# Which operand TensorE holds still: weight blocks instead of activations in a hybrid decoder layer

## The chip, the cores and the metric

The kernel runs on the 8 cores of one Trainium2 chip, as one program. Each core computes its own 72 output rows (64 prompt tokens and the 8 tokens of one sample) and streams all the weights. Nothing is exchanged between the cores. The metric is the device time of the slowest core in microseconds (us).

## The reference, cut to what matters

One layer of a hybrid decoder, all in fp32. The sizes: D_MODEL 2048, D_FF 8192, 8 query heads and 2 key-value heads of 128, a recurrent width of 1024, 512 prompt tokens with 16 meta tokens before them, and 8 samples of 8 tokens.

```python
u = rmsnorm(h, norm_mix_g)
q, k, v, xr, gr = split(u @ w_in)            # 1024 | 256 | 256 | 1024 | 1024 columns
attn = sink_attention(q, k, v)               # window of 128, sinks, relative bias
hr = rg_lru(causal_conv(xr))                 # scan over all tokens
rec = hr * gelu(gr)
h = h + concat(rmsnorm(attn), rmsnorm(rec)) @ w_out
h = h + square(relu(rmsnorm(h) @ w_up)) @ w_down
y = rmsnorm(h)
```

## The kernel before

**Slabs.** The weights come as 172 slabs of 1 MB (128 partitions x 2048 fp32), in the order of use: 28 slabs of the input projection (8 of kind "xr", 4 "kv", 8 "q", 8 "gr"), 8 "att" and 8 "rec" slabs of the output projection, 64 "up" and 64 "down". One queue (SyncE's) loads them all into a ring of places; the load of a slab waits until the slab that was in its place has been used.

**Precision.** Each fp32 matmul is made of three fast ones on rounded operands (fp32r). ScalarE rounds a slab into `w_hi` (`high`, L746), VectorE subtracts that from the slab in place, which gives `w_lo` (`low`, L976). The activations are split in the same way. A product is w_hi·x_hi + w_hi·x_lo + w_lo·x_hi.

**Matmuls.** For "xr" (function `xr`, L490) blocks of the weights, 128 x 128, are the stationary operand, the operand that is loaded into the array, and the activations of all 536 tokens stream through as the moving one, in two halves of 268 columns: 96 matmuls a slab. For all other slabs (function `rows`, L507) the activations of the core's own 72 tokens are stationary and the weights stream through, 512 columns at a time: 4 tiles x 3 products = 12 matmuls a slab. Their results have tokens on the partitions. So after every fourth slab a result has to be turned (four transposes, L600) before it can feed the next projection.

**Order.** The input projection runs in 8 rounds, one for each block of 128 recurrent channels: xr slab, then 2 or 4 other slabs, with a piece of the attention after the first of them and the two gates of the recurrence (fp32 matmuls, L568) after the second or third. VectorE follows each round with `branch_out` (L1051 on), `taps` (the convolution, L1062), `decay` and `states` (the scan, L1086). Then come att, rec, up and down slabs; all 64 up slabs are done before the first down slab. The order on each engine is written out by hand and kept by semaphores. The first "att" slab follows the last xr slab at once, since the norm of the attention's result is applied to the product.

Of the kernel before, what the change touches and what calls it, by code (L numbers as in the profile page):

```python
# [14 lines left out]
P = 128  # L25
# [31 lines left out]


# [4 lines left out]
S_OUT = TP + HIST  # L63

# [10 lines left out]
KS = SLAB // CB  # L75
BETWEEN = [["kv"] * 4, ["q"] * 4, ["q"] * 4, ["gr"] * 2, ["gr"] * 2, ["gr"] * 2, ["gr"] * 2, []]
# [7 lines left out]
N_UP = D_FF // CB  # L84
N_OUT = D_MODEL // CB
S_ATT = len(ORDER)
S_REC = S_ATT + N_OUT * HEADS // KS
S_UP = S_REC + N_OUT * NB // KS
S_DOWN = S_UP + N_UP * KT // KS
SLABS = S_DOWN + N_OUT * HT // KS  # L90

RING, FROM_ATT, ONCE, FROM_REC = 9, 3, 4, 2
PLACES = RING + FROM_ATT + ONCE + FROM_REC

S_FROM_ATT = X_SLAB[5] + 2 + RING
S_ONCE = S_ATT - 1 + RING + FROM_ATT
S_FROM_REC = S_ONCE + ONCE + 5
JOINS = {S_FROM_ATT + i: RING + i for i in range(FROM_ATT)}  # L100
JOINS.update({S_ONCE + i: RING + FROM_ATT + i for i in range(ONCE)})
JOINS.update({S_FROM_REC + i: RING + FROM_ATT + ONCE + i for i in range(FROM_REC)})

ONCE_AFTER = {S_ONCE + i: a for i, a in enumerate((1, 2, 2, 3))}
IS_ONCE = range(RING + FROM_ATT, RING + FROM_ATT + ONCE)

HI_RING = 3

GAIN_BANKS = [0, 1, 4, 5]
Y_ACT = 896  # L110

XG = 2

X_DVE = [1, 3, 5, 7, 9, 11, 13]

S_START = 4

SQ_POOL = 12


def x_by_act(k):

    return k + 1 - sum(i <= k for i in X_DVE)


def slabs_ahead(n):

    return list(range(X_SLAB[n] + (2 if n else S_START), X_SLAB[n + 1] + 2))


def _places():

    place, before = [], []
    nxt = 0
    for s in range(SLABS):
        if s < RING or s in JOINS:
            place.append(JOINS.get(s, s))
            before.append(None)
        else:
            while place[nxt] in IS_ONCE:  # L140
                nxt += 1
            place.append(place[nxt])
            before.append(nxt)
            nxt += 1
    return place, before
# [6 lines left out]
         ("g_att", HEADS), ("g_rec", NB), ("g_mlp", KT), ("sink_p", PAIRS), ("sink_s", 1), ("h0", NB * HIST),  # L152
         ("hist", NB * HIST)]
# [8 lines left out]
def _groups():  # L162

    out = []
    for name in ("kv", "q", "gr"):
        slabs = [i for i, k in enumerate(ORDER) if k == name]
        per = KT // KS
        out += [(name, slabs[i:i + per]) for i in range(0, len(slabs), per)]
    for name, first, count, per in (("att", S_ATT, N_OUT, 2), ("rec", S_REC, N_OUT, 2), ("up", S_UP, N_UP, KT // KS),
                                    ("down", S_DOWN, N_OUT, HT // KS)):  # L170
        out += [(name, list(range(first + i * per, first + (i + 1) * per))) for i in range(count)]
    return out

# [3 lines left out]
G_KV, G_Q, G_GR, G_ATT, G_REC, G_UP, G_DOWN = (next(i for i, g in enumerate(GROUPS) if g[0] == n)  # L177
                                               for n in ("kv", "q", "gr", "att", "rec", "up", "down"))
# [14 lines left out]
def hymba_core(nc, weights, x_t, x_own, params, consts, rel_bias, onehot, gy_mask, key_mask, force, w_gates, cache_kt,  # L193
               cache_v, cache_k_rows, cache_v_rows, g_fin, y, kv_prev_o, kv_own_o, conv_o, lru_o, keep_k, keep_v):
# [16 lines left out]


    X_BYTES = KT * T * 4
    reg_x = region(2 * X_BYTES)
    x_hi = sb("x_hi", [KT, T], F32R, reg_x)
    x_lo = sb("x_lo", [KT, T], F32R, reg_x + X_BYTES)
    x_raw = sb("x_raw", [KT, T], F32, reg_x + X_BYTES)

    def part(at, limit):
        at = [at]  # L220

        def take(name, shape, dt=F32):
# [7 lines left out]
    GROUP = KS * T * 4  # L230
    once_at = [reg_x, reg_x + GROUP, reg_x + X_BYTES + GROUP, reg_x + X_BYTES + 2 * GROUP]
    h = sb("h", [D_MODEL], F32, reg_x + X_BYTES)
    assert SLAB * 4 <= GROUP and D_MODEL * 4 <= GROUP
    HID_BYTES = HT * OWN * 4
    hid_hi = sb("hid_hi", [HT, OWN], F32R, reg_x)
    hid_lo = sb("hid_lo", [HT, OWN], F32R, reg_x + X_BYTES + GROUP)
    others = part(reg_x + HID_BYTES, reg_x + X_BYTES)
    u_hi = others("u_hi", [KT, OWN], F32R)
    u_lo = others("u_lo", [KT, OWN], F32R)
    hid_tm = others("hid_tm", [2, CB])  # L240
    u_f = others("u_f", [2, KS, OWN])
# [32 lines left out]
    ATT_BYTES = max(ATT_BYTES, FROM_ATT * SLAB * 4)
    reg_t = region(ATT_BYTES)

    assert T <= LB and ATT_BYTES >= (KT - 5) * LB
    sq = [sb(f"sq{k}", [T], F32, reg_l + k * LB if k < 5 else reg_t + (k - 5) * LB) for k in range(KT)]
    att = part(reg_t, reg_t + ATT_BYTES)
    bias_p = att("bias_p", [PAIRS, NKEY])  # L280

    probs = att("probs", [PAIRS, NKEY])
    reg_p = reg_t + 4 * PAIRS * NKEY
    oneh = sb("oneh", [GY], F32, reg_p)
    gym = sb("gym", [GY], F32, reg_p + 4 * GY)
    gy = sb("gy", [GY], F32, reg_p + 8 * GY)
    assert 3 * GY <= PAIRS * NKEY
    kmask = att("kmask", [NKEY])
    bias_s = att("bias_s", [NKEY_S])
    probs_s = att("probs_s", [NKEY_S])  # L290
    ck = att("ck", [KV, P])
    cv = att("cv", [KV, P])
    kv_prev = att("kv_prev", [2 * KV * P])
    kv_own = att("kv_own", [2 * KV * P])
    k_t = att("k_t", [KV, WINDOW + OWN])
    q_p = att("q_p", [HEADS, OWN_P])
    q_s = att("q_s", [HEADS, DEC_T])
    pt_prev = att("pt_prev", [KV, 2 * P])
    pt_own = att("pt_own", [KV, 2 * P])
    pt_s = att("pt_s", [2, ROWS_S])  # L300
    place_at += [reg_t + i * SLAB * 4 for i in range(FROM_ATT)] + once_at + [reg_l + i * SLAB * 4 for i in range(FROM_REC)]
    w_raw = [sb(f"w_raw{i}", [SLAB], F32, a) for i, a in enumerate(place_at)]
    w_lo = [sb(f"w_lo{i}", [SLAB], F32R, a) for i, a in enumerate(place_at)]

    par = small("par", [NPAR])
    con = small("con", [2, P])
    nrm = small("nrm", [8, 4])
    ssq = small("ssq", [2, N_OUT])
# [7 lines left out]


    GEL_BYTES = 4 * (3 * CB + NB * OWN)
    reg_q = region(GEL_BYTES)
    q_tm = sb("q_tm", [HEADS * P], F32, reg_q)  # L320
    gain = sb("gain", [D_MODEL], F32, reg_q)
    assert HEADS * P <= 2 * CB and D_MODEL * 4 <= GEL_BYTES
    others = part(reg_q, reg_q + GEL_BYTES)
    gel = others("gel", [2, CB])
    gel_t = others("gel_t", [CB])
    hs_own = others("hs_own", [NB, OWN])
    stat = small("stat", [6, PAIRS + 1])
    o = small("o", [HEADS, OWN])
    o_hi = small("o_hi", [HEADS, OWN], F32R)
    reg_o = region(HEADS * OWN * 4)  # L330
    o_f = sb("o_f", [HEADS, OWN], F32, reg_o)
    o_lo = sb("o_lo", [HEADS, OWN], F32R, reg_o)
    fsum = small("fsum", [2, OWN])
    assert top[0] <= nc.sbuf_usable_end, top[0] - nc.sbuf_usable_end
    mix = [(o, o_f, o_hi, o_lo), (rec, rec_f, rec_hi, rec_lo)]
    ident, ones = con[:, 0, :], con[:, 1, :]

# [10 lines left out]
    h_landed, gain_landed, kv_stored, stored = sem("h_landed"), sem("gain_landed"), sem("kv_stored"), sem("stored")  # L348
    hi_ready, lo_ready, slab_used = sem("hi_ready"), sem("lo_ready"), sem("slab_used")
# [1057 lines left out]
```

## Time and profile before

| | us |
|---|---|
| median of 3 runs | 651.39 (649.47 to 651.54) |
| the profiled execution, its own time | 650.16 |
| its span, slowest core (core 4) | 648.4 |
| spans of the 8 cores | 645.4 to 648.4 |
| granted clock of the 8 cores, mean | 0.976 to 0.987 |
| TensorE (PE) busy | 611.9 (94%) |
| VectorE (DVE) busy | 543.6 (84%) |
| ScalarE (ACT) busy | 436.9 (67%) |
| GpSimd (POOL) busy | 35.3 (5%) |

The profile's times are microseconds from the start of the span. PE is TensorE's matmuls, PEld its loads of stationary operands, which can run beside them. "L507" is line 507 of the kernel. A granted clock of 1.00 is 2.4 GHz, 0.50 is 1.2 GHz. The recorded duration of a matmul contains its passage through the array, so matmuls overlap in the records, and the distance from one start to the next is what one costs in a stream. In a row of a stretch the columns are: from:to, length, then busy us and number of instructions of PE, PEld, DVE, ACT and POOL, the granted clock, the share of the DMA engines and GB/s. In a timeline: start, length, engine, line, operation, result<-operands, shapes, count, and in brackets the idle time before it and what ended it. In grouped rows: count | busy us, mean ns of one | idle us before. One fp32 matmul shows as two records in PE and two in PEld.

### The profile page before, as it was taken

How to read it: one execution, taken by the hardware profiler on the slowest of the kernel's cores; microseconds unless marked ns; L12 is line 12 of the kernel's file. 1: busy time of each engine (PE TensorE's matmuls, PEld its weight loads, DVE VectorE, ACT ScalarE, POOL GpSimd, SP SyncE). 2: the span in 40 equal slices, each digit the busy share in tenths (PEclk: the TensorE clock that was granted, in tenths of full speed). 3: DMA queues.
4: the chain of work that ended last, by engine and by line, in shares of the span. 5: the costliest groups of instructions: out<-in, count | busy, mean ns of one | idle time of the engine just before them, and what ended most of it. 6: DMA issues, size and time to landing. Idle time of an engine off the chain costs nothing.

```text
span 648.4 us, 7661 instructions; the slowest of 8 cores (645.4 to 648.4 us)
## 1 busy us (share of the span) xinstructions
PE 611.9 (94%) x3013; PEld 415.4 (64%) x3013; DVE 543.6 (84%) x496; ACT 436.9 (67%) x373; POOL 35.3 (5%) x23
## 2 busy tenths in 40 slices
PE   0699999999999978999999999999999999999994
PEld 0686977988798744666666666666656666666652
DVE  6999679797769899989889898898876888888774
ACT  5824686595658664877777777777756767766663
POOL 3800000000010016000000000000000000000000
PEclk9799999999999997999999999999999999999998
DMA  8959859855377979699999999999999999999991
GB/s 230 333 137 320 270 160 275 301 201 203 130 268 255 350 263 331 208 327 347 329 345 347 336 335 330 336 352 343 336 338 334 340 348 342 335 338 337 338 336 40
DMA packets 31173, 190.01 MB, mean 293 GB/s; under 512 B 3705, under 2 KB 6497, under 8 KB 9049
## 3 DMA queue, kind: packets, MB, share of 16 engines
q1 hardware_dynamic: 30190, 188.49, 86.7%
q10 hardware_dynamic: 948, 1.04, 0.6%
q8 instruction: 24, 0.39, 0.2%
q14 instruction: 11, 0.09, 0.1%
HBM read 187.96 MB, written 1.80 MB: 293 GB/s over the span
## 4 chain that ended last, share of the span: by engine, by line
PE 73%; DVE 11%; DMA 7%; ACT 4%; issue 2%; POOL 1%; POOLq 1%; SPq 0%; DVEq 0%; ACTq 0%
PE ps L507 60%; PE ps L490 8%; DMA w_raw<-weights 7%; DVE w_lo L976 4%; PE ps L568 2%; ACT w_hi L746 1%; DVE x_lo L1020 1%; POOL rec L960 1%; PE ps L600 1%; DVE xp L1086 1%; POOLq L1393 1%; DVE x_hi L1015 1%; DVE xc L1062 1%; ACT L787 1%; PE ps L695 1%
## 5 line engine op out<-in xcount | busy, mean ns | idle before, releaser
L976 DVE TENSOR_TENSOR w_lo<-w_raw,w_hi 128x2048 fp32r<-128x2048 f32 x172 | 391.7, 2288 | 55.3 <-ACT w_hi L746 54.7
L746 ACT ACTIVATE w_hi<-w_raw 128x2048 fp32r<-128x2048 f32 x172 | 327.7, 1915 | 112.0 <-PE ps L507 83.1
L507 PE MATMUL ps<-w_hi,hid_lo 128*72 128x512 f32 x256 | 101.5, 397 | 0.0
L507 PE MATMUL ps<-w_hi,hid_hi 128*72 128x512 f32 x256 | 101.2, 395 | 0.1
L507 PE MATMUL ps<-w_hi,u_hi 128*72 128x512 f32 x256 | 101.3, 396 | 0.0
L507 PE MATMUL ps<-w_hi,u_lo 128*72 128x512 f32 x256 | 100.3, 392 | 0.0
L490 PE MATMUL ps<-x_hi,w_hi 128*128 128x268 f32 x256 | 56.6, 304 | 19.7 <-ACT w_hi L746 14.6
L507 PE MATMUL ps<-w_lo,hid_hi 128*72 128x512 f32 x256 | 69.9, 395 | 0.7 <-DVE w_lo L976 0.6
L507 PE MATMUL ps<-w_lo,u_hi 128*72 128x512 f32 x256 | 69.6, 393 | 0.0
L490 PEld LDWEIGHTS ps<-x_hi,w_hi 128*128 128x128 f32 x256 | 42.3, 198 | 21.7 <-ACT w_hi L746 14.6
L490 PE MATMUL ps<-x_lo,w_hi 128*128 128x268 f32 x256 | 54.5, 296 | 0.0
L507 PEld LDWEIGHTS ps<-w_lo,hid_hi 128*72 128x72 f32 x256 | 35.8, 142 | 25.7 <-DVE w_lo L976 3.8
L507 PEld LDWEIGHTS ps<-w_hi,hid_hi 128*72 128x72 f32 x256 | 36.2, 142 | 24.6 <-issue 2.5
L507 PEld LDWEIGHTS ps<-w_hi,hid_lo 128*72 128x72 f32 x256 | 36.4, 142 | 23.0 <-issue 0.6
L507 PEld LDWEIGHTS ps<-w_lo,u_hi 128*72 128x72 f32 x256 | 36.2, 141 | 22.9
L507 PEld LDWEIGHTS ps<-w_hi,u_hi 128*72 128x72 f32 x256 | 36.2, 141 | 21.5
L507 PEld LDWEIGHTS ps<-w_hi,u_lo 128*72 128x72 f32 x256 | 36.2, 141 | 21.4
L490 PEld LDWEIGHTS ps<-x_lo,w_hi 128*128 128x128 f32 x256 | 42.2, 199 | 0.0
L507 PE MATMUL ps<-w_hi,x_hi 128*72 128x512 f32 (+1 forms) x96 | 39.4, 411 | 0.0
L507 PE MATMUL ps<-w_hi,x_lo 128*72 128x512 f32 (+1 forms) x96 | 38.5, 401 | 0.0
L490 PE MATMUL ps<-x_hi,w_lo 128*128 128x268 f32 x256 | 38.2, 293 | 0.0
L490 PEld LDWEIGHTS ps<-x_hi,w_lo 128*128 128x128 f32 x256 | 35.1, 196 | 0.0
(203 smaller groups left out, 569.1 us busy)
## 6 DMA issues: line engine op xcount, KB each, us to landing
w_raw<-weights SPq DMA_DIRECT2D x172, 1024.0 KB, 16.5
x_raw<-x_t SPq DMA_DIRECT2D x8, 536.0 KB, 12.7
gate_w<-w_gates ACTq DMA_DIRECT2D x6, 128.0 KB, 6.7
h<-x_own SPq DMA_DIRECT2D x1, 576.0 KB
gy_dram<-gy SPq DMA_DIRECT2D x1, 512.0 KB
bias_p<-gy_dram SPq DMA_DIRECT2D x8, 48.0 KB
y<-h SPq DMA_DIRECT2D x1, 324.0 KB
forced<-force SPq DMA_DIRECT2D x1, 269.5 KB, 20.1
```

The costliest lines, as they stand in the source:

```text
L490: ins = nc.tensor.matmul(ps[:, half, 0:HALF], w[:, k * P:(k + 1) * P], x[:, k, half * HALF:(half + 1) * HALF], start=k == 0 and x is x_hi ...
L507: ins = nc.tensor.matmul(ps[0:t1 - t0, bank, :], x[:, k0 + j, t0:t1], w[:, j * CB:(j + 1) * CB], start=first and j == 0 and w is wh and x ...
L568: ins = nc.tensor.matmul(ps[:, 2 + 2 * gi + c, 0:w], gate_w[:, n % 2, gi, :], xc[:, c * LH:c * LH + w], start=True, stop=True)
L600: ins = nc.tensor.transpose(ps[:, bank, j * OWN:(j + 1) * OWN], src[0:OWN, j * P:(j + 1) * P], ident[0:OWN, 0:OWN])
L695: ins = nc.tensor.matmul(ps[0:OWN, GAIN_BANKS[j], :], ones[0:1, 0:OWN], gain[0:1, j * CB:(j + 1) * CB], start=True, stop=True)
L746: A(w_hi[s % HI_RING][:, :], w_raw[PLACE[s]][:, :], ACT.Copy).then_inc(hi_ready, 1)
L787: ins = A(dst[:, c * LH:c * LH + w], ps[:, b + c, 0:w], ACT.Tanh, bias=half_b[:, gi, n:n + 1], scale=0.5)
L960: step(nc.gpsimd.tensor_tensor(t[:, 0:w, :], t[:, 0:w, :], t[:, w:2 * w, :], ALU.add))
L976: v.tensor_tensor(w_lo[p][:, :], w_raw[p][:, :], w_hi[s % HI_RING][:, :].bitcast(F32), ALU.subtract).then_inc(lo_ready, 1)
L1015: v.tensor_scalar(x_hi[:, k, :], x_raw[:, k, :], col("g_mix", k), None, ALU.mult).then_inc(xhi_dve, 1)
L1020: v.scalar_tensor_tensor(x_lo[:, k, :], x_raw[:, k, :], col("g_mix", k), x_hi[:, k, :].bitcast(F32), ALU.mult, ALU.subtract).then_inc(xlo_ ...
L1062: ins = v.scalar_tensor_tensor(xc[:, :], xp[:, j:j + LT], col("conv_w", n + j * NB), xc[:, :], ALU.mult, ALU.add)
```

## The change

- **Weights stationary everywhere but "kv".** "q", "gr", "att", "rec", "up" (function `tiles`) and "down" (function `down`) load 128 x 128 blocks of the weights. A slab has 16 blocks. Each block of `w_hi` takes one matmul whose moving operand is the high and low parts of the 72 tokens side by side (144 columns); each block of `w_lo` takes one with the high parts (72 columns): 32 weight loads and 32 matmuls a slab. Results have channels on the partitions, so the transposes of q, of the gelu branch, of h and of the hidden activations are gone, and with them `spread_gain` (L695). "kv" and "xr" keep their matmuls ("xr" in another order).
- **Alternating up and down slabs.** LATE orders them up 0, up 1, up 2, down 0, up 3, down 1, ... The 16 sums of "down" stay in 6 of the 8 PSUM banks through the whole stage.
- **Buffers.** 2 places for `w_hi` instead of 3. A place is free when the 16 matmuls with `w_hi` are done (`hi_used`) and `low` has read it. The ring of slabs has 11 places from the start and 8 more in the space of x, joined during the last xr slab.
- **Norms.** The norms of the two mixer results are applied to the activations before the output projection, so the first "att" slab waits for `mix_lo_ready`, which VectorE gives after `branch_out` and `taps` of the last round. Sums over channels are now matmuls with a matrix of ones in fp32: `h_sums_of`, two per "rec" slab, and 16 over y at the end. The sums of squares of x go from GpSimd to ScalarE and VectorE.
- **Rounds.** In rounds 1 to 6 ScalarE and VectorE now handle a second slab ahead of `tap0` and `branch_out`; ScalarE's needs the place of the slab right behind xr.

```diff
-RING, FROM_ATT, ONCE, FROM_REC = 9, 3, 4, 2
-HI_RING = 3
+LAG = 2
+LATE = []
+for _j in range(HT + LAG):
+    LATE += [("up", _j)] * (_j < HT) + [("down", _j - LAG)] * (_j >= LAG)
+RING, FROM_X = 11, 8
+HI_RING = 2
...
-        def rows(s, k0, outs, first, last):
-            for w in (wh, wl):
-                if w is wl:
-                    low_ready(s)
-                for bank, hi, lo, t0, t1 in outs:
                     for j in range(KS):
-                        for x in (hi, lo) if w is wh else (hi,):
-                            ins = nc.tensor.matmul(ps[0:t1 - t0, bank, :], x[:, k0 + j, t0:t1], w[:, j * CB:(j + 1) * CB],
...
+        def tiles(s, outs, both, first, last):
+            pe.wait_ge(hi_ready, s + 1)
+            for place, pairs in outs:
+                for b, k in pairs:
+                    ins = mm(place, w_hi[s % HI_RING][:, b * P:(b + 1) * P], both(k), start=first, stop=False,
+                             skip_group_check=True)
+                    first = False
+            ins.then_inc(hi_used, 1)
+            pe.wait_ge(lo_ready, s + 1)
+            for place, pairs in outs:
+                for b, k in pairs:
+                    ins = mm(place[:, 0, :], w_lo[PLACE[s]][:, b * P:(b + 1) * P], both(k)[:, 0, :], start=False,
+                             stop=last and (b, k) == pairs[-1], skip_group_check=True)
+            ins.then_inc(slab_used, 1)
...
             elif name in ("att", "rec"):
+                pe.wait_ge(mix_lo_ready, which + 1)
+                tiles(s, [(halves(bank, m)[:, 0, :, :], [(m * NB + k, k) for k in range(NB)]) for m in range(KT2)],
+                      lambda k: mix[which][2][:, :, k, :], True, True)
             else:
+                if j == 0:
+                    pe.wait_ge(u_lo_ready, N_MIX)
+                tiles(s, [(halves(bank, 0)[:, 0, :, :], every)], lambda k: u_s[:, :, k, :], True, True)
...
+        def down(s, j):
+            pe.wait_ge(hi_ready, s + 1)
+            pe.wait_ge(hid_lo_ready, j + 1)
+            both = hid_s[:, j % HID_RING, :, :]
+            for bank, m0, n in Y_BANKS:
+                for m in range(m0, m0 + n):
+                    ins = mm(halves(bank, m - m0)[:, 0, :, :], w_hi[s % HI_RING][:, m * P:(m + 1) * P], both,
+                             start=j == 0 and m == m0, stop=False, skip_group_check=True)
+            ins.then_inc(hi_used, 1)
+            pe.wait_ge(lo_ready, s + 1)
...
+        def h_sums_of(i):
+            pe.wait_ge(h_squared, i + 1)
+            for m in range(KT2):
+                ins = mm(ps[:, 1, 0:OWN], ones, h_sq[:, i % 2, m, :], start=i == 0 and m == 0,
+                         stop=i == N_MIX - 1 and m == KT2 - 1)
...
             if s >= HI_RING:
-                act.wait_ge(slab_used, s - HI_RING + 1)
+                act.wait_ge(hi_used, s - HI_RING + 1)
+                act.wait_ge(lo_ready, s - HI_RING + 1)
             A(w_hi[s % HI_RING][:, :], w_raw[PLACE[s]][:, :], ACT.Copy).then_inc(hi_ready, 1)
...
                 low(ahead.pop(0))
+                if n == NB - 1:
+                    mix_scale(0)
                 states(n - 1)
+                if ahead:
+                    low(ahead.pop(0))
             branch_out(n)
             taps(n)
+            if n == 7:
+                mix_low(0)
```

## Rows read from the trace of the kernel before

**Rows 1.** The page: span, busy times, the splitting of slabs on DVE and ACT

```profile
span 648.4 us, 7661 instructions; the slowest of 8 cores (645.4 to 648.4 us)
PE 611.9 (94%) x3013; PEld 415.4 (64%) x3013; DVE 543.6 (84%) x496; ACT 436.9 (67%) x373; POOL 35.3 (5%) x23
L976 DVE TENSOR_TENSOR w_lo<-w_raw,w_hi 128x2048 fp32r<-128x2048 f32 x172 | 391.7, 2288 | 55.3 <-ACT w_hi L746 54.7
L746 ACT ACTIVATE w_hi<-w_raw 128x2048 fp32r<-128x2048 f32 x172 | 327.7, 1915 | 112.0 <-PE ps L507 83.1
```

**Rows 2.** Stretches: the 64 up slabs, then the 64 down slabs

```profile
273.10:454.40 181.30, 181.30 (x833) 112.39 (x832) 162.70 (x105) 136.76 (x98) 0.00 (x0) 1.00 0.99 335
454.40:639.70 185.30, 184.40 (x782) 109.33 (x780) 148.06 (x72) 121.91 (x70) 0.00 (x0) 0.99 0.96 325
```

**Rows 3.** The chain that ended last, in order of time, end of the down slabs

```profile
598.49 32.90 DMA w_raw<-weights
```

**Rows 4.** Groups of weight loads on PEld, shapes kept apart

```profile
L490 PEld LDWEIGHTS ps<-x_lo,w_hi 128*128 128x128 f32 x256 | 42.2, 199 | 0.0
L507 PEld LDWEIGHTS ps<-w_hi,hid_lo 128*72 128x72 f32 x256 | 36.4, 142 | 23.0 <-issue 0.6
L600 PEld LDWEIGHTS ps<-con,hid_tm 72*128 72x128 f32 x64 | 6.5, 140 | 3.0
```

**Rows 5.** Timeline of PEld: the first two fp32r weight loads of a kv slab

```profile
57.13 0.19 PEld L507 LDWEIGHTS ps<-w_hi,x_hi 128*128 128x128 f32 x1
57.24 0.19 PEld L507 LDWEIGHTS ps<-w_hi,x_lo 128*128 128x128 f32 x1
```

**Rows 6.** Timeline of PE: matmuls of an xr slab in their stream

```profile
99.79 0.41 PE L490 MATMUL ps<-x_lo,w_hi 128*128 128x268 f32 x2
100.03 0.41 PE L490 MATMUL ps<-x_hi,w_hi 128*128 128x268 f32 x2
```

**Rows 7.** Timeline of PE: four transposes and the matmul behind them

```profile
448.75 0.42 PE L600 MATMUL ps<-con,hid_tm 72*128 72x72 f32 x4
448.96 0.43 PE L507 MATMUL ps<-w_hi,u_hi 128*72 128x512 f32 x1
```

**Rows 8.** Stretches around changes of the granted clock

```profile
27.60:33.10 5.50, 5.35 (x22) 5.06 (x23) 5.43 (x6) 3.45 (x2) 2.67 (x2) 0.50 1.00 335
33.20:38.30 5.10, 5.07 (x38) 4.69 (x38) 5.07 (x7) 0.00 (x0) 0.00 (x0) 1.00 0.60 204
172.10:176.00 3.90, 3.90 (x19) 2.37 (x17) 2.84 (x7) 3.20 (x3) 0.00 (x0) 1.00 0.85 336
176.50:179.80 3.30, 3.30 (x9) 1.93 (x8) 3.30 (x2) 1.33 (x3) 0.00 (x0) 0.50 0.35 142
251.60:254.90 3.30, 1.16 (x8) 0.65 (x7) 2.38 (x3) 0.40 (x2) 2.33 (x1) 1.00 0.95 313
255.00:258.30 3.30, 3.30 (x10) 1.79 (x9) 2.98 (x5) 2.12 (x3) 0.00 (x0) 0.50 0.97 338
```

**Rows 9.** Timeline: small attention matmuls; then matmuls and a load at half clock

```profile
174.65 0.30 PEld L649 LDWEIGHTS ps<-pt_s,cv 128*128 128x128 f32 x2 [0.33 <-issue]
255.19 0.63 PE L507 MATMUL ps<-w_hi,rec_hi 128*72 128x512 f32 x1
255.19 0.24 PEld L507 LDWEIGHTS ps<-w_hi,rec_lo 128*72 128x72 f32 x1 [0.18 <-issue]
255.62 0.63 PE L507 MATMUL ps<-w_hi,rec_lo 128*72 128x512 f32 x1
```

**Rows 10.** Timeline behind the last xr slab, which ends at 213.6

```profile
213.81 0.44 DVE L1051 TENSOR_TENSOR xp<-ps,rb 128x268 f32<-128x268 f32 x1
215.71 2.41 DVE L1062 SCALAR_TENSOR_TENSOR xc<-xp,par,xc 128x539 f32<-128x539 f32 x3 [0.99 <-ACT xc L772]
```

**Rows 11.** The chain that ended last: the gates of one round

```profile
180.56 1.83 PE ps L568 x8
```

**Rows 12.** Timeline of the tail

```profile
643.83 0.33 SPq L464 DMA_DIRECT2D y<-h  x1
```

More of the change, by code:

```diff
@@ L162, in _groups @@
 def _groups():
-    out = []
-    for name in ("kv", "q", "gr"):
+    out = [("kv", [i for i, k in enumerate(ORDER) if k == "kv"])]
+    for name in ("q", "gr"):
         slabs = [i for i, k in enumerate(ORDER) if k == name]
[L167 to L171, printed above, removed]
+        out += [(name, slabs[i:i + KT2]) for i in range(0, len(slabs), KT2)]
+    out += [("att", [S_ATT + i]) for i in range(N_MIX)]
+    out += [("rec", [S_REC + i]) for i in range(N_MIX)]
+    out += [("up", [S_UP + i]) for i, (kind, _) in enumerate(LATE) if kind == "up"]
     return out
@@ L300, in hymba_core @@
[L300 to L303, printed above, removed]
+    assert reg_kv + 2 * TILES <= reg_g
+    o = sb("o", [HEADS, OWN], F32, reg_a)
+    o_f = sb("o_f", [HEADS, OWN], F32, reg_a + TILES)
+    o_s = sb("o_s", [2, HEADS, OWN], F32R, reg_a + 2 * TILES)
@@ L468, in _, with xr_block @@
     def _(pe):
-        def low_ready(s):
-            pe.wait_ge(lo_ready, s + 1)
+        mm = nc.tensor.matmul
+        def xr_block(s, k, part_hi, first, last):
+            lhs = (w_hi[s % HI_RING] if part_hi else w_lo[PLACE[s]])[:, k * P:(k + 1) * P]
+            for a in (0, 1) if part_hi else (0,):
+                for half in range(2):
+                    ins = mm(ps[:, half, 0:HALF], lhs, x_s[:, a, k, half * HALF:(half + 1) * HALF],
+                             start=first and a == 0, stop=last)
+            return ins
         def xr(n):
@@ L533, in slab @@
             elif name in ("att", "rec"):
[L534 to L543 removed]
+                which = int(name == "rec")
@@ L689, in _ @@
                     gates(n)
[L691 to L699 removed]
+        for s in range(S_ATT, S_UP):
             slab(s)
[L701 to L702 removed]
@@ new lines, in _ @@
+            if s > S_REC:
+                h_sums_of(s - S_REC - 1)
+        for i, (kind, j) in enumerate(LATE):
+            s = S_UP + i
+            if kind == "up":
+                slab(s)
+            else:
+                down(s, j)
+            if i == 0:
+                h_sums_of(N_MIX - 1)
+        for b, (_, m0, n) in enumerate(Y_BANKS):
+            pe.wait_ge(y_squared, b + 1)
+            for m in range(m0, m0 + n):
+                ins = mm(ps[:, 6, 0:OWN], ones, y_sq[:, m, :], start=m == 0, stop=m == KT - 1)
```

1004 lines of the change are left out of this document (477 added, 527 removed).

## The prediction

> **What bounds the kernel now.** I read the page first, then the late stretches, the chain of work that ended last, the groups of weight loads, and timelines at single instants. The page shows TensorE busy for 94% of the span; VectorE and ScalarE need 2.29 and 1.92 us to split a slab [rows 1]. The stretches show what a slab costs in the stage that fills most of the time: 64 up slabs take 181.3 us and 64 down slabs 185.3, so 2.83 and 2.90 us each, with PE busy all the while and the transfers at 335 and 325 GB/s and nearly full [rows 2]. Twelve 512-column matmuls at 0.229 us are 2.75 of it, the transposes the rest. The last 33 us of the down slabs go by the transfers [rows 3]: a slab of 1.05 MB at 335 GB/s lands every 3.1 us, and what had landed ahead is used up by then. So PE bounds, the transfers stand close behind, and after them VectorE's 2.29. The question is what PE pays for a slab once the weights are the stationary operand.
>
> **The price of a slab.** In the changed kernel 160 slabs (all but xr and kv) have 32 matmuls, each with a weight load of 128 columns, and only 144 or 72 moving columns. The moving columns alone would be 16 x 216 = 3456 a slab, 1.44 us at 2.4 GHz. But the load has to fit too. A load of 128 columns in fp32r stands at 199 ns in the records, one of 72 at 142 [rows 4]: it costs by the column. Its occupation shows where two loads follow each other with nothing in flight: 57.13 to 57.24, 0.11 us [rows 5]. In an xr slab the same load hides under 268 moving columns, 0.112 us of streaming, and two matmuls come every 0.24 us [rows 6], so about 0.01 is paid on top. Transposes show a stream in which loads bind: 128 columns loaded, 72 moved, four in 0.21 us [rows 7]; load and matmul overlap there, and the pace is the load's. Theirs is the cheap kind of load, 140 ns for 128 columns against 199 [rows 4], which fp32r doesn't get. So an fp32r matmul of 144 or 72 columns costs 0.11 + 0.01 = 0.118 us; the bounds are 0.11 (the load alone) and 0.122 (the xr pace). A slab costs 32 x 0.118 = 3.79 us at full clock, against 2.75.
>
> **The clock.** That price holds at 2.4 GHz only. The granted clock fell to 1.2 GHz after a stretch with PE idle for two thirds of it (251.6 to 254.9, 1.16 us busy), but also after 172.1 to 176.0, in which PE's records fill all 3.90 us: these are the attention's small matmuls, each behind a weight load of its own [rows 8, 9]. It rose again at 33.1 after matmuls of 268 columns had followed each other without a break, and it stays up through all the 512-column streams [rows 8, 2]. So loading weights doesn't keep the clock up, moving columns does. Now the changed kernel has one place where PE stands still for certain: the first att slab waits for `mix_lo_ready`, behind `branch_out` and `taps` of the last round. In the trace xr ends at 213.6, `taps` at 218.1 [rows 10], then comes `mix_low`, 0.75 by its shape: 5.5 us. The clock falls there. Behind it no dense stream comes any more: 144 slabs in a row are bound by loads, in the manner of the stretch at 172. At 1.2 GHz their moving columns are an even smaller part of what PE could stream than in the matmuls between idle gaps that kept it down before 27.6. I take it that it stays down to the end. A load at half clock costs double: a 512-column matmul goes from 0.229 to 0.43 us from start to start, a 72-column load from 0.14 to 0.24 as recorded [rows 9, 4]. So 2 x 0.11, less what the rounding of 0.11 may hide: I take 0.215 a matmul, 6.9 us a slab; bounds 0.21 and 0.225 (two xr matmuls at half clock, 268 columns each, come to 0.45 by their columns).
>
> At one place a rule of the Trainium skill speaks the other way. TensorE: Matmul & The Clock Gate, in its closing table, says that PE kept continuously busy gets its full clock; by it the clock would come back during the att slabs, and the sum would be that of the second case below. In this trace the stretch at 172.1 was continuously busy by its records, and the clock fell [rows 8]; the rule's "busy" must be read as columns moved.
>
> **The sum, against the profiled execution (span 648.4).**
> - Up to the end of the last xr slab, 213.6 before. The start: GpSimd's sums beside VectorE and a reciprocal over 536 columns go, squares and two long reductions come, 5 us gained (bounds: 10 gained, 5 lost). 16 q and gr slabs x (3.79 - 2.75) = +16.6. Transposes of q: -0.5. In rounds 3 to 6 `tap0` and `branch_out` stand behind a split that needs the slab behind xr half done: the convolution is ready 10.7 us after xr instead of 4.5, the gates are due after 7.6 plus the attention's piece, so +6 in all. The clock: each of these four rounds has such a wait or a piece of attention, with load-bound slabs at its sides. A fall costs 1.8 on the gates, which take 1.83 at full clock [rows 11], about 1.2 on the slab and 3 on the next xr, whose dense stream brings it back: 4 x 6 = +24. Sum 254. Bounds 230 (no fall) and 310 (the q and gr slabs all at half).
> - The wait ahead of att: 5.5.
> - 16 + 128 slabs x 6.9 = 993.
> - Gates of the last round at half clock 3.6; 16 column sums over h, two fp32 passes each, 2 x 0.215, so 7; waits ahead of the first rec slab (norm, split) 4 and of the first up slab 2. Together 17. Nothing of it is hidden, since PE is the bound.
> - Splits of slabs, hidden-layer work and transfers lie beside: 6.9 us a slab covers VectorE's 2.29 and some 0.9 for an up slab, and takes 152 GB/s. If that cover went (slabs at 3.1 us or less), the transfers would be next.
> - Tail. Before, 8.8 us from the last matmul to the end, 4.6 of them the store from its issue at 643.83 [rows 12]. Now: 16 fp32 sums over y 7, norm 1.5, two multiplications 1.5, store 4.5: 14.
>
> 254 + 5.5 + 993 + 17 + 14 = 1283.5. The profiled execution's own time is 650.16, 1.8 above its span, and the median of the runs lies 1.2 above that: 1286.
>
> **The other ways it could go.**
> 1. *The clock comes back.* Load-bound streams hold 2.4 GHz once they run without waits. For it: a slab is 32 matmuls without any gap, and at full clock they move more columns than the stretch at 172 did. Against: the same stretch, and that it must rise from 1.2 GHz. Front 235, wait 5.5, 144 x 3.79 = 546, extras 12, tail 12: 810, and 3 for the difference of the measures: 814. If it comes and goes, anything between this and 1286.
> 2. *Faster: weights load at the rate of the transposes' loads.* Place: the loads of the 160 slabs; then a matmul costs the longer of load and columns, 0.07 and 0.06 us, a slab 2.1. PE is no bound then; the transfers are: some 270 us up to the first up slab with 19 slabs landed ahead, then 109 x 3.1 = 338, and 12 for the rest: about 620. It decides from 0.087 us a matmul downward, where case 1's sum (814 at 0.1185, 5120 matmuls) meets 651. Against: 0.11 between two loads with nothing in flight [rows 5], and 199 against 140 ns [rows 4].
>  TensorE: Matmul & The Clock Gate, Back-to-back issue gap, gives about 81 ns a matmul for a stream of pairs of load and matmul at 128 columns. By that figure a slab would cost 2.6 us, the transfers would bind, and the result would be the 620 of this case. In the trace two such loads stand 0.11 apart [rows 5].
> 3. *Load and matmul don't overlap.* 0.215 + 0.09 = 0.305 at half clock, 9.8 us a slab: 1700. Against: the transposes [rows 7].
>
> **Chances.** The forecast (load-bound and at half clock from att on) 0.78, the clock back all the way 0.09, back for parts 0.05, faster by rival 2 0.04, no overlap 0.04. The forecast's own range is 1215 (front 230, 0.21 a matmul) to 1400 (front 310, 0.225). With part of the mixed cases 1130 to 1420. A difference under 0.3% couldn't be told from none. Faster 0.04, same 0.01, slower 0.95.
>
> **What would show it.** Step by step in the new profile: loads and matmuls of `tiles` and `down` start 0.21 to 0.22 us apart from about 260 us on, and 0.118 in the q slabs at full clock; the granted clock 0.5 from the wait ahead of att to the end, a mean near 0.6 over the span; a wait of PE for `mix_lo` of 5 to 6 us; a gate wait in round 6; slabs 6.9 us apart, transfers at about 150 GB/s and ScalarE waiting for PE rather than for slabs. It would be wrong if the clock rose again during att or up slabs, if matmuls stood closer than 0.11 at full clock, or if the wait ahead of att didn't exist.

## The result and the profile after

The changed kernel takes 1287.45 us (median of 4 runs, 1286.69 to 1288.03) against 650.43 (649.04 to 651.54) for the kernel before, of which there is now a fourth run: a ratio of 1.9795, 95% interval 1.9746 to 1.9845. The forecast was 1286. Five of its terms were missed by 6 to 16 us, and their errors nearly cancel (below).

The page of the profile after, answering to [rows 1]; the line PEclk is the granted clock in 40 slices, in tenths of full speed.

```profile
span 1286.0 us, 14518 instructions; the slowest of 8 cores (1282.9 to 1286.0 us)
PE 1216.6 (95%) x6185; PEld 1197.8 (93%) x6185; DVE 602.1 (47%) x842; ACT 444.2 (35%) x423; POOL 12.3 (1%) x24
PEclk9699988855555555555555555555555555555555
L751 ACT ACTIVATE w_hi<-w_raw 128x2048 fp32r<-128x2048 f32 x172 | 328.3, 1911 | 562.5 <-PE ps L518 341.6
L518 PEld LDWEIGHTS ps<-u_s,w_hi 128*128 128x128 f32 x1024 | 226.1, 333 | 2.1 <-issue 2.1
```

PE is busy for 95% of the span and has 6185 matmuls instead of 3013. A weight load stands at 333 ns as recorded, against 199 in [rows 4]: it ran at half clock. ScalarE sat idle for 562.5 us ahead of its splits, 341.6 of it put down to the up slabs' matmuls on PE; before it was 112.0 [rows 1].

Stretches of the kernel after, core 6. Columns: stretch, length, busy time of PE, PEld, DVE, ACT, POOL, then the granted clock, the share of the DMA engines, GB/s.

```profile
75.00:155.00 80.00, 77.79 (x647) 76.71 (x646) 55.09 (x87) 48.21 (x50) 2.47 (x8) 1.00 0.68 217
155.00:255.00 100.00, 93.66 (x637) 87.75 (x637) 55.11 (x107) 49.34 (x72) 4.88 (x8) 0.87 0.37 132
255.00:268.00 13.00, 0.00 (x0) 0.00 (x0) 10.89 (x23) 4.23 (x6) 0.00 (x0) 0.57 1.00 335
398.00:830.00 432.00, 432.00 (x2026) 432.00 (x2027) 178.94 (x231) 129.18 (x97) 0.00 (x0) 0.50 0.44 153
830.00:1272.00 442.00, 442.00 (x2074) 442.00 (x2074) 182.12 (x227) 129.34 (x97) 0.00 (x0) 0.50 0.32 112
```

In the first stretch, rounds 1 and 2, the clock is full; in the second it falls once in each of four rounds, for 6.8 us each, so 0.87 in the mean; in the third PE stands still. The last two rows answer to [rows 2]: PE is busy for every microsecond of 874, the clock is 0.50 (1.2 GHz) all the while, and the transfers have fallen from 335 and 325 GB/s to 153 and 112. PE has no idle time there, so the time of this stretch is set by PE's own pace.

The pace, PE's timeline: first the two passes of a q slab at full clock and the start of the xr slab behind it, then a down slab and the beginning of an up slab at half clock. A row is a pass of 16 matmuls; the distance of two starts is what a pass costs.

```profile
100.08 2.10 PE L518 MATMUL ps<-x_s,w_hi 128*128 128x144 f32 x16
102.02 1.92 PE L525 MATMUL ps<-x_s,w_lo 128*128 128x72 f32 x16
103.77 6.42 PE L449 MATMUL ps<-x_s,w_hi 128*128 128x268 f32 x50
...
419.15 3.67 PE L569 MATMUL ps<-hid_s,w_hi 128*128 128x144 f32 x16
422.61 3.56 PE L575 MATMUL ps<-hid_s,w_lo 128*128 128x72 f32 x16
425.98 3.67 PE L518 MATMUL ps<-u_s,w_hi 128*128 128x144 f32 x16
```

The w_lo pass with 72 moving columns takes 103.77 - 102.02 = 1.75 us at full clock, 0.109 a matmul, and 425.98 - 422.61 = 3.37 at half, 0.211 a matmul. The pass with twice the columns takes nearly the same, 422.61 - 419.15 = 3.46. The whole slab is 425.98 - 419.15 = 6.83 us.

The wait ahead of the first att slab, lines picked from the timelines of ACT and DVE; the last xr matmul ends at 254.7 and the first att matmul starts at 268.1.

```profile
253.71 1.91 ACT L751 ACTIVATE w_hi<-w_raw 128x2048 fp32r<-128x2048 f32 x1 [7.04 <-issue]
255.72 2.29 DVE L969 TENSOR_TENSOR w_lo<-w_raw,w_hi 128x2048 fp32r<-128x2048 f32 x1 [7.46 <-ACT w_hi L751]
262.73 0.44 DVE L1040 TENSOR_TENSOR xp<-ps,rb 128x268 f32<-128x268 f32 x1
264.63 2.41 DVE L1051 SCALAR_TENSOR_TENSOR xc<-xp,par,xc 128x539 f32<-128x539 f32 x3 [0.98 <-ACT xc L774]
267.23 0.76 DVE L1148 TENSOR_TENSOR o_s<-o_f,o_s 128x576 fp32r<-128x576 f32 x1
```

Before, `branch_out` began 0.2 us behind xr [rows 10]; now it begins 8 us behind it. It stands on DVE behind a split (255.72) whose first half on ScalarE (253.71) had to wait for a `w_hi` place. There are two such places, and in the last round the xr slab gives its place back only with its last w_hi matmul, 1 us before it ends.

The start: the two reductions over squares, as the trace lists this line's instructions.

```profile
L1015 DVE TENSOR_REDUCE rb<-sq x1: 10556/10556/10556, 33.4 to 33.4; 128x536 f32<-128x4288 f32 x1
L1015 DVE TENSOR_REDUCE sq_b<-sq x1: 10494/10494/10494, 46.2 to 46.2; 128x536 f32<-128x4288 f32 x1
```

Each took 10.5 us, and the splits of slabs stand behind them on DVE: PE was idle for 7.1 us ahead of 46.3 and for 7.5 us ahead of 57.6, and the second xr slab started at 75.3.

### The profile page after: what moved, and what is told of

Same layout as the page of the kernel before. It is cut to its first block, busy times and chain, and to the rows that moved or that the text cites. A ratio compares the mean times of both kernels' runs of the same rounds, so it can differ in the third digit from the quotient of the medians.

```text
span 1286.0 us, 14518 instructions; the slowest of 8 cores (1282.9 to 1286.0 us)
## 1 busy us (share of the span) xinstructions
PE 1216.6 (95%) x6185; PEld 1197.8 (93%) x6185; DVE 602.1 (47%) x842; ACT 444.2 (35%) x423; POOL 12.3 (1%) x24
## 4 chain that ended last, share of the span: by engine, by line
PE 90%; DVE 4%; issue 3%; ACT 2%; DMA 1%; SPq 1%; DVEq 0%
PE ps L518 23%; PE ps L525 22%; PE ps L569 17%; PE ps L575 17%; PE ps L449 7%; PE ps L600 2%; DMA w_raw<-weights 1%; PE ps L508 1%; DVE w_lo L969 1%; ACT w_hi L751 1%; DVE rb L1015 1%; DVE sq_b L1015 1%; SPq L390 1%; PE ps L737 1%; PE ps L684 0%
## 5 line engine op out<-in xcount | busy, mean ns | idle before, releaser
L751 ACT ACTIVATE w_hi<-w_raw 128x2048 fp32r<-128x2048 f32 x172 | 328.3, 1911 | 562.5 <-PE ps L518 341.6
L518 PE MATMUL ps<-u_s,w_hi 128*128 128x144 f32 x1024 | 234.7, 418 | 1.9 <-issue 1.9
L569 PE MATMUL ps<-hid_s,w_hi 128*128 128x144 f32 x1024 | 234.7, 418 | 0.0
L518 PEld LDWEIGHTS ps<-u_s,w_hi 128*128 128x128 f32 x1024 | 226.1, 333 | 2.1 <-issue 2.1
L525 PE MATMUL ps<-u_s,w_lo 128*128 128x72 f32 x1024 | 227.6, 405 | 0.0
L575 PE MATMUL ps<-hid_s,w_lo 128*128 128x72 f32 x1024 | 227.6, 405 | 0.0
L525 PEld LDWEIGHTS ps<-u_s,w_lo 128*128 128x128 f32 x1024 | 226.1, 333 | 0.0
L569 PEld LDWEIGHTS ps<-hid_s,w_hi 128*128 128x128 f32 x1024 | 226.1, 333 | 0.0
L575 PEld LDWEIGHTS ps<-hid_s,w_lo 128*128 128x128 f32 x1024 | 226.1, 333 | 0.0
L449 PE MATMUL ps<-x_s,w_hi 128*128 128x268 f32 x512 | 73.6, 303 | 14.2 <-ACT w_hi L751 14.2
L449 PEld LDWEIGHTS ps<-x_s,w_hi 128*128 128x128 f32 x512 | 69.9, 202 | 15.8 <-ACT w_hi L751 14.2
L518 PE MATMUL ps<-o_s,w_hi 128*128 128x144 f32 x128 | 29.0, 414 | 18.8 <-issue 13.5
```

What stands on the lines that cost most here:

```text
L449: ins = mm(ps[:, half, 0:HALF], lhs, x_s[:, a, k, half * HALF:(half + 1) * HALF], start=first and a == 0, stop=last)
L518: ins = mm(place, w_hi[s % HI_RING][:, b * P:(b + 1) * P], both(k), start=first, stop=False, skip_group_check=True)
L525: ins = mm(place[:, 0, :], w_lo[PLACE[s]][:, b * P:(b + 1) * P], both(k)[:, 0, :], start=False, stop=last and (b, k) == pairs[-1], skip_gr ...
L569: ins = mm(halves(bank, m - m0)[:, 0, :, :], w_hi[s % HI_RING][:, m * P:(m + 1) * P], both, start=j == 0 and m == m0, stop=False, skip_gro ...
L575: ins = mm(halves(bank, m - m0)[:, 0, 0, :], w_lo[PLACE[s]][:, m * P:(m + 1) * P], both[:, 0, :], start=False, stop=j == HT - 1, skip_grou ...
L751: A(w_hi[s % HI_RING][:, :], w_raw[PLACE[s]][:, :], ACT.Copy).then_inc(hi_ready, 1)
```

## The experiments

Each is told with its edit against the changed kernel, except the last but one, which is against the kernel before.

**1. More columns behind the same loads.**

```diff
-    ins = mm(place[:, 0, :], w_lo[PLACE[s]][:, b * P:(b + 1) * P], both(k)[:, 0, :], start=False,
+    ins = mm(place, w_lo[PLACE[s]][:, b * P:(b + 1) * P], both(k), start=False,
```
and the same in `down`.

> The changed kernel, with its w_lo matmuls moving both halves of the operand (144 columns instead of 72), so a slab moves 4608 columns instead of 3456 behind the same 32 weight loads; the product of the two low parts is added, nothing is left out. Theory A (the load sets the pace of every such matmul, and the clock, once down, isn't raised by streams in which the load binds): slabs stay 6.83 us apart at a granted clock of 0.5, total 1287, within 10. Theory B (what PE moves decides the clock, and a third more columns is enough to raise it): the clock rises in att or up, slabs go to 3.49 us, total 820 to 870. Theory C (moved columns add to the load instead of hiding behind it): slabs grow by 16 x 72 columns, 0.48 us at full clock and 0.96 at half, total near 1425.

Measured: 1285.8 us (1285.6 to 1286.1), ratio 1.9739. Stretch of core 6:

```profile
398.00:1270.00 872.00, 872.00 (x4090) 872.00 (x4089) 361.71 (x459) 258.90 (x194) 0.00 (x0) 0.50 0.38 132
```

Theory A: 1152 more moved columns a slab cost nothing at all, so the load sets the pace, and they don't raise the clock either.

**2. The clock brought up once.**

```diff
                 if j == 0:
                     pe.wait_ge(u_lo_ready, N_MIX)
+                    pe.wait_ge(hi_ready, s + 1)
+                    fill_u(bank, 24)
...
+        def fill_u(bank, n):
+            for _ in range(n):
+                mm(ps[:, bank, 144:504], w_hi[S_UP % HI_RING][:, 0:P], u_s[:, 0, 0:5, :], start=False, stop=False,
+                   skip_group_check=True)
```

> The changed kernel with one burst of 24 matmuls of 360 columns ahead of the first up slab, into columns of PSUM that nobody reads; everything else as it is. They cost 24 x 0.3 = 7 us at half clock, less if the clock rises in them. Theory A (two stable states: load-bound slabs hold full clock once it is up, as the q slabs of rounds 1 and 2 did, and don't raise it from half): the clock rises in the burst and stays up to the tail; 128 slabs x 3.49 instead of 6.83, so 1287 - 427 = 860, plus some us. Theory B (load-bound slabs let the clock fall wherever they run): it falls again after the burst, total 1290. Between the two: it holds for a while, and one late split drops it for good.

Measured: 1283.7 us (1283.5 to 1283.8). Stretches of core 6 behind the burst, then PE's timeline around the fall:

```profile
402.80:412.90 10.10, 9.93 (x90) 9.78 (x88) 6.43 (x16) 5.08 (x6) 0.00 (x0) 1.00 0.57 192
413.00:420.00 7.00, 7.00 (x35) 7.00 (x35) 6.22 (x9) 3.19 (x3) 0.00 (x0) 0.50 0.51 169
```

```profile
396.08 5.57 PE L563 MATMUL ps<-u_s,w_hi 128*128 128x360 f32 x24 [1.88 <-issue]
401.49 1.90 PE L518 MATMUL ps<-u_s,w_hi 128*128 128x144 f32 x16
...
411.15 2.06 PE L525 MATMUL ps<-u_s,w_lo 128*128 128x72 f32 x16 [0.17 <-DVE w_lo L976]
413.01 3.67 PE L576 MATMUL ps<-hid_s,w_hi 128*128 128x144 f32 x16
```

The burst raised the clock on every core, slabs ran at 3.5 us for a while, and on this core it fell to half at 412.9 and stayed there; on the other seven it fell between 411 and 418 us. Theory B: slabs with 144 and 72 columns don't hold full clock. In rounds 1 and 2 three such slabs in a row had kept it (115.70 to 126.34 us in the second), but with xr slabs and gates around them, which move more columns in the same time. The one break in this stretch, 411.15 - 409.00 = 2.15 us for a pass that takes 1.83 elsewhere, could still have been the cause; experiment 4 has the same break and decides it.

**3. Half of each load in the up slabs.**

```diff
-    ins = mm(place, w_hi[s % HI_RING][:, b * P:(b + 1) * P], both(k), start=first, stop=False,
+    ins = mm(place[0:m], w_hi[s % HI_RING][:, b * P:b * P + m], both(k), start=first, stop=False,
```
the same for w_lo, with m = 64 in all up slabs but the first. The kernel leaves out half of the rows of the hidden layer.

> The changed kernel, whose up slabs (all but the first) load 64 of the 128 weight columns for each matmul, so half of the hidden layer's rows aren't computed; the moving columns, waits and transfers are the same, and down slabs are as they were. Theory A (a slab's price is its loads, by the column): at half clock a load of 64 columns costs 0.107 us and 144 columns moved 0.12, so an up slab takes 16 x 0.12 + 16 x 0.107 = 3.6 us instead of 6.83; total 1287 - 63 x 3.2 = 1085 if the clock stays at half, and less, towards 700, if the shorter up slabs bring it back. Theory B (a matmul costs a fixed issue time whatever is loaded): up slabs stay at 6.8 us, total 1287.

Measured: 793.8 us in the profiled execution (spans 775.3 to 792.0). A second run took 1006.2; four of its cores had a mean clock of 0.65 to 0.73, and whether their clock rose late of its own isn't known. PE's timeline, first at half clock (core 0), then at full clock (core 3):

```profile
423.17 2.16 PE L518 MATMUL ps<-u_s,w_hi 128*64 128x144 f32 x16
425.13 1.86 PE L525 MATMUL ps<-u_s,w_lo 128*64 128x72 f32 x16
426.80 3.67 PE L569 MATMUL ps<-hid_s,w_hi 128*128 128x144 f32 x16
```

```profile
442.79 1.28 PE L518 MATMUL ps<-u_s,w_hi 128*64 128x144 f32 x16
443.90 1.10 PE L525 MATMUL ps<-u_s,w_lo 128*64 128x72 f32 x16
444.83 1.99 PE L569 MATMUL ps<-hid_s,w_hi 128*128 128x144 f32 x16
446.66 1.92 PE L575 MATMUL ps<-hid_s,w_lo 128*128 128x72 f32 x16
448.41 1.28 PE L518 MATMUL ps<-u_s,w_hi 128*64 128x144 f32 x16
```

At half clock an up slab takes 426.80 - 423.17 = 3.63 us, the 3.6 of theory A. At full clock the w_lo pass takes 0.93 us with 64 weight columns and 1.75 with 128, for the same 72 moved columns: 0.058 and 0.109 a matmul. The load is the price, by the column; where it is halved and 144 columns move, the pass takes 1.11 us, 0.069 a matmul, nearer to the 0.060 of its columns at 2.4 GHz.

The shorter up slabs also brought the clock back, and not at the first try. It rose on all eight cores at 405 to 410 us, fell again on seven of them after about 7 us, and rose on these for good at 439 to 451. In the 7 us PE had waited twice for a split (0.31 and 0.47 us on core 0), but core 3 had such waits too and kept its clock; what tells them apart stays open. From then on it stayed up to the tail, with the unchanged down slabs between them. Stretches of core 0:

```profile
407.00:413.60 6.60, 5.82 (x64) 5.52 (x63) 6.32 (x13) 3.91 (x5) 0.00 (x0) 1.00 0.84 298
414.00:446.50 32.50, 32.46 (x202) 32.25 (x202) 19.80 (x24) 12.50 (x11) 0.00 (x0) 0.50 0.60 205
448.00:600.00 152.00, 152.00 (x1739) 152.00 (x1738) 147.89 (x189) 109.97 (x82) 0.00 (x0) 1.00 0.98 332
```

So a stream whose loads are lighter raises the clock by itself, which the unchanged stream never did behind 398 us.

**4. Experiments 1 and 2 together.** No other edit.

> The changed kernel with both edits of before: the burst of 24 matmuls ahead of the first up slab, and the w_lo matmuls with 144 moving columns. The burst alone held full clock only from 399.3 to 412.9, so that load-bound slabs let it fall. Theory A (the share of a load-bound stream that is moved columns decides whether it holds full clock): a slab now moves 4608 columns, 1.92 us of its 3.49, instead of 1.44; if that is enough the clock stays up to the tail, 128 x 3.49 instead of 6.83, total about 860. Theory B (a stream in which loads bind loses the clock whatever it moves beside them): it falls again some 12 us after the burst, total 1283 to 1288.

Measured: 873.0 us (872.2 to 873.8), ratio 1.3407. Stretches of core 6:

```profile
402.80:412.90 10.10, 9.94 (x90) 9.79 (x88) 7.44 (x16) 6.10 (x6) 0.00 (x0) 1.00 0.64 208
413.00:866.00 453.00, 449.61 (x4025) 449.45 (x4023) 358.88 (x456) 254.00 (x192) 0.00 (x0) 1.00 0.71 249
```

and PE's timeline at the break:

```profile
408.03 1.95 PE L518 MATMUL ps<-u_s,w_hi 128*128 128x144 f32 x16
410.13 2.01 PE L525 MATMUL ps<-u_s,w_lo 128*128 128x144 f32 x16 [0.16 <-DVE w_lo L976]
```

Theory A, and the clearest result of the study: one edit gives 2 us, the other 4, both together 414. The break behind the first slabs is there too (410.13 - 408.03 = 2.10 us, against 2.15 in the other kernel) and doesn't matter. The clock held on all eight cores. In these slabs the columns moved behind the loads decide whether full clock is kept; the burst decides whether there is a full clock to keep.

**5 and 6. Added work.** In every up slab and every down slab but the last three, 4 or 8 more matmuls of 360 columns into columns that nobody reads, spread evenly, besides the burst; the w_lo matmuls with 72 columns as they were.

> The changed kernel with the burst ahead of the first up slab and 4 more matmuls of 360 columns in every up and down slab but the last three, into columns that nobody reads. The work of the slabs is the same and nothing is left out. A filler is longer than the load behind it and costs its columns, 0.15 us at full clock and 0.30 at half. Theory A (moved columns decide): the slab moves 4896 columns; the clock holds, a slab takes 3.49 + 0.6 = 4.1 us, total 400 + 128 x 4.1 + 15 = 940, so that added work makes the kernel 340 us faster. Theory B (not enough, or it isn't columns): the clock falls after the burst and a slab takes 6.83 + 1.2 = 8.0 us, total 1435.

> As the kernel with 4 fillers in a slab, with 8. Theory A: a slab takes 3.49 + 1.2 = 4.7 us, total 400 + 128 x 4.7 + 15 = 1015. Theory B: 6.83 + 2.4 = 9.2 us, total 1590. If 4 fillers aren't enough and 8 are, this run alone shows the rise.

Measured: 956.2 and 1038.0 us. Stretch of core 6 with 4 fillers:

```profile
405.00:940.00 535.00, 535.00 (x4562) 535.00 (x4561) 358.94 (x451) 257.83 (x191) 0.00 (x0) 1.00 0.64 215
```

Theory A in both, 1.7 and 2.3% above its numbers. About 500 useless matmuls beside the burst make the kernel 327 us faster than the burst alone. Twice as many only cost: 82 us for another 500.

**7. The front repaired.**

```diff
-            step(v.tensor_reduce(dst[:, :], sq[:, k0:k0 + X_HALF, :].rearrange("p k t -> p t k"), AX.X, ALU.add))
+            for w in (4, 2):
+                step(v.tensor_tensor(sq[:, k0:k0 + w, :], sq[:, k0:k0 + w, :], sq[:, k0 + w:k0 + 2 * w, :], ALU.add))
+            step(v.tensor_tensor(dst[:, :], sq[:, k0, :], sq[:, k0 + 1, :], ALU.add))
```
and in the last round the mix norm, `tap0`, `branch_out`, `taps` and `mix_low` go ahead of the split on ScalarE and VectorE.

> The changed kernel with two repairs ahead of att: the squares of x are added by three additions of whole tiles for each half instead of a reduction over a strided view; and in the last round the mix norm, tap0, branch_out and taps go ahead of the split that waits for the last xr slab. Theory A (both are waits on the path, seen as 10.5 us for each reduction, PE idle 46.3 to 38.8 and 57.6 to 49.5, and 13.4 us ahead of att): the additions cost 2144 + 1072 + 536 elements at 1.05 ns, 3.9 us for a half, and xr(1) starts 10 to 13 us earlier than 75.3; the wait ahead of att shrinks from 13.4 to 5 or 6; total 1287 - 20 = 1267, or a little less if the clock's fall at 41.8 goes too. Theory B (the clock and not those waits sets the front, and the time comes back elsewhere): total within 5 of 1287.

Measured: 1273.4 us, 14 less. Timeline of DVE at the start, then of PE at both places, core 6:

```profile
32.92 3.70 DVE L1019 TENSOR_TENSOR sq<-sq 128x2144 f32<-128x2144 f32 x2 [2.03 <-ACT sq L770]
36.66 0.72 DVE L1020 TENSOR_TENSOR rb<-sq 128x536 f32<-128x536 f32 x1
```

```profile
58.92 1.01 PE L622 MATMUL ps<-oneh,relb 32*8 32x256 f32 x2 [4.62 <-DMA gym<-gy_mask]
...
251.36 3.66 PE L518 MATMUL ps<-o_s,w_hi 128*128 128x144 f32 x16 [5.46 <-issue]
```

A half of the squares costs 4.4 us instead of 10.5, 12 in all, but only 6 of it reach the second xr slab (68.96 instead of 75.3): PE then waited for the mask's transfer, which SyncE issues only when the sums over x are done (`x_sums`). The wait ahead of att became 5.5 us, up to 251.4. Both waits were on the path; the gain at the start was half of what was expected.

**8. A sum moved off GpSimd, in the kernel before.** There the squares of the rec branch are added on GpSimd while PE waits for them, ahead of the clock's fall at 255 [rows 8].

```diff
-        group_sum(1)
...
                     if s == S_ATT + 4:
                         mix_low(1)
+                        step(v.tensor_tensor(rec[:, :, :], rec[:, :, :], rec[:, :, :], ALU.mult))
+                        for w in (NB // 2, NB // 4):
+                            step(v.tensor_tensor(rec[:, 0:w, :], rec[:, 0:w, :], rec[:, w:2 * w, :], ALU.add))
+                        v.tensor_tensor(fsum[:, 1, :], rec[:, 0, :], rec[:, 1, :], ALU.add).then_inc(fsum_ready, 1)
```

> The kernel before, with the squares of the rec branch added up on VectorE behind the split of the mix instead of on GpSimd. There the chain on GpSimd ran from 239.9 to 253.9, PE waited for it from 251.8 to 254.0, and the clock fell to half for the slab behind it. Theory A (that wait and the half clock behind it are on the path): the sum is ready by 246 at the latest, 2 us of waiting and about 2 us of half clock go, VectorE's 1.6 us more are hidden, ratio 0.993 to 0.997. Theory B (the late stages run into the transfers, which give back what the front gains): ratio 0.998 to 1.002.

Measured: 650.64 us, ratio 0.999, 95% interval 0.9982 to 0.9999. The chain that ended last, in order of time, ends nearly as in [rows 3]:

```profile
598.70 33.11 DMA w_raw<-weights
```

On core 4 the clock no longer fell at 255, up started at 270.7 instead of 273.1 and the last down matmul began at 636.3 instead of 639.2, but the slowest core of the profile (2) ended in a wait for slabs. Theory B for the most part: a gain of 0.1% is at the edge of what can be told.

**9. All repairs.** Experiments 1, 2 and 7, and constants moved through PE in its waits ahead of the first and fourth att slab and the first rec slab (14, 20, 12 fp32 matmuls of 216 columns).

> The changed kernel with everything that helped: squares added by whole tiles, the last round's norm and convolution ahead of the split, w_lo matmuls with 144 moving columns, the burst ahead of the first up slab; and besides, matmuls of 216 fp32 columns of constants into unread columns during PE's waits in the late stages: 14 ahead of the first att slab, 20 ahead of the fourth, 12 ahead of the first rec slab. 216 fp32 columns are 0.36 us at full clock, 0.72 at half. Theory A (with 144 columns behind every load, a stream holds full clock as long as PE's waits are filled): att and rec run at 3.5 us a slab too; 873 - 13.5 for the front - 16 x 3.34 - 5 for gates and sums = 801, plus up to 8 for fillers that are longer than the waits: 800 to 812. Theory B (att and rec have more waits than are filled, and one of them drops the clock until the burst ahead of up): 873 - 13.5 = 860, plus up to 10 for the fillers at half clock. In neither case does it reach the kernel before, 651: 144 slabs x 3.55 = 511 alone stand against its 144 x 2.85 = 410.

Measured: 841.8 us (841.0 to 842.6), ratio 1.2944, between the two theories. Stretches of core 4:

```profile
252.00:300.00 48.00, 43.90 (x288) 43.14 (x287) 30.14 (x43) 19.64 (x17) 4.70 (x4) 0.84 0.76 261
300.00:370.00 70.00, 66.39 (x351) 65.73 (x352) 32.47 (x51) 24.38 (x35) 0.00 (x0) 0.62 0.42 150
380.00:815.00 435.00, 434.83 (x3895) 434.69 (x3894) 346.75 (x433) 249.78 (x185) 0.00 (x0) 1.00 0.75 262
```

On core 4 the clock held through the last xr slab and five att slabs, until an unfilled wait from 281.0 to 284.9; the fillers ahead of rec brought it back at 308.9, and waits of 0.6 and 1.5 us at 318.9 and 323.5 cost it again until the burst. It is the fastest of the changed forms, and 29% slower than the kernel before.

## Why the prediction was right, and where it was not

**The price of a slab.** Load-bound, as forecast. 0.109 us a matmul at full clock, the load alone; the 0.01 added to it from the xr pace wasn't there. At half clock 6.83 us a slab, not 6.9. Rival 2 fell on the 0.109. The Trainium skill, TensorE: Matmul & The Clock Gate, Back-to-back issue gap, gives about 81 ns for a pair of load and matmul at N = 128. The fp32r streams here, with 72 and 144 moved columns behind loads of 128, ran at 109 ns and above. Rival 3 wanted 0.305 us a matmul at half clock and fell on 6.83 / 32 = 0.213.

Of the 638 us between the two spans the clock takes some 480, as an estimate from these rows (144 slabs at 6.83 instead of 3.49 us), the loads some 90 in the same slabs (3.49 instead of 2.83 to 2.90), the front 41 and the wait ahead of att 13.

**The clock.** It fell in the wait ahead of att and was at half to the end, with one exception: behind the last round's fp32 gates it rose during the third att slab on five of the eight cores, on core 6 for 3.4 us from 287.6, until a wait of 5.3 us at 290. The forecast had named a rise during att as a sign of being wrong; this one gave back 2 us. The forecast said that the clock would stay down because loads bind and few columns move: experiments 1 to 6 show this for the up and down slabs, and show also that it takes two things, a rise and enough columns behind each load. Rival 1 in its wording (load-bound streams hold 2.4 GHz once they run without waits) is refuted by experiment 2 for 72 and 144 columns, and holds in experiment 4 for 144 and 144. The Trainium skill says in the closing table of TensorE: Matmul & The Clock Gate that TensorE gets its full clock when it is kept busy continuously. This doesn't hold here: busy 432.00 of 432.00 us at 0.50.

Three readings that the forecast leaned on don't carry it, so that it came to the right outcome partly by luck. The stretch at 172.1 isn't bound by loads: they fill 2.37 of its 3.90 us [rows 8], and its matmuls are fp32 ones with 256 and 32 columns. The slabs at half clock don't move fewer columns than the matmuls before 27.6, of which there were 8 with 268 columns in the 4.6 us from 22.9: that makes 466 columns a us, and 3456 in 6.9 us make 501. And "moving columns does" is too wide. In the kernel before, the clock also fell in or just behind `spread_gain`, on core 4 at 483.6 and on the other seven between 479 and 483, although PE moved 512 columns at a time there without a break:

```profile
479.76 3.65 PE L695 MATMUL ps<-gain,con 1*72 1x512 f32 x8
480.00:483.60 3.60, 3.60 (x9) 1.03 (x8) 2.84 (x2) 1.91 (x1) 0.00 (x0) 1.00 1.04 344
483.70:487.00 3.30, 3.30 (x10) 1.79 (x9) 0.75 (x1) 0.00 (x0) 0.00 (x0) 0.50 1.01 330
```

The stationary operand has one row there (1*72). What the experiments show of columns holds for fp32r matmuls with all 128 rows; no run here separates rows, columns and data type.

**Term by term** (core 6, against the span of 1286.0):

| term | forecast | measured |
|---|---|---|
| start, to the second xr slab (64.4 before) | 59 | 75.3 |
| rounds 1 to 7 more than before (149.2) | 46 | 30.2 |
| front, to the end of the last xr slab | 254 | 254.7 |
| wait ahead of att | 5.5 | 13.4 |
| 144 slabs | 993 | 981 |
| gates, sums and waits behind them | 17 | 23 |
| tail | 14 | 13.5 |

The slabs are 144 at 6.83 us, less 2 us for the one that ran in part at full clock.

- *The start* failed by 16 us. The step said 5 gained, with two long reductions beside. The trace of before had no reduction over a strided view, and the step names no row for their price; they took 10.5 us each. Experiment 7 shows 4.4 for the same sum by whole tiles.
- *The rounds* were oversized by as much, which hid the first error. 16 q and gr slabs cost 0.74 more each (3.49), 12 instead of 16.6. The waits ahead of the gates were 3.2, 2.2, none and 3.6 us, 9 instead of 6. The four falls of the clock came where they were foreseen, but what remains for them is 30.2 + 0.5 - 12 - 9 = 10 us, 2.5 each instead of 6.
- *The wait ahead of att* missed the queue: the step counted `branch_out`, `taps` and `mix_low`, as in [rows 10], and not the norm, the scan and the split that stand ahead of them in the last round. Experiment 7 moved the split and got 5.5.
- *Behind it*: gates 3.3, sums over h 6.8, one more sum for the rec branch 0.4, and waits of 5.3, 5.1 and 2.1 us. The first wait wasn't foreseen: `h` of the second att slab stands on DVE behind the last round's `decay`.

The sum, 1283.5, came out 2.5 us under the span, and the forecast 1.5 under the median, by errors of -16, +16, -8, +12 and -6. That loads bind and that the clock stays at half was right, and it makes most of the time; the closeness was luck. The ends of the forecast's range don't follow from the bounds named with them: 230 and 0.21 a matmul add up to 1237, not 1215, and 310 and 0.225 to 1386, not 1400. And 3.79 us a slab is 32 x 0.1185; 32 x 0.118 is 3.78.

## What to carry to other kernels

Price a matmul by the longer of its weight load and its moving columns, and use the wide side of the problem as the moving one: with 72 tokens, weights as the stationary operand turn 12 matmuls of 512 columns into 32 loads of 128. Where loads bind, look at the granted clock before anything else: here it halved the pace and no wait showed it; then see both what could raise it and whether the stream behind can keep it. And before a term is written down for an operation that the trace doesn't have in that shape, bound it from both sides: two of the errors here, of 16 and 8 us, were a strided reduction and a queue not read to its end.

## What the runs showed of the hardware

- A load of fp32r weights costs by the column and by the clock: 128 columns 0.109 us at full and 0.211 at half, 64 columns 0.058 and 0.104. Up to 144 moved columns lie behind a load of 128 almost free (a pass of 16 takes 1.83 instead of 1.75 us at full clock).
- A load-bound stream had two lasting states. With 144 columns behind every load it kept 1.2 GHz for 872 us (experiment 1) and full clock for 453 us (experiment 4), by nothing but 24 matmuls ahead of it.
- The clock can fall while TensorE is busy without a break: in the kernel before after 3.65 us of fp32 matmuls of 512 columns with one stationary row, and in experiment 2 with PE busy for 9.93 of the last 10.10 us, in slabs with 144 and 72 columns.
- VectorE's reduction over 128x4288 with its inner axis strided took 10.5 us; three additions that do the same work took 4.4.
